# Token-ordered expert table: the largest ranked expert swapped with the smallest between the fourth and the last place

**Profiler page.** One profiled execution on the slowest core, in us unless ns is written; L12 is line 12 of the kernel. 1 busy time (PEld: TensorE's weight loads), 2 busy tenths in 40 slices (PEclk: granted clock), 3 DMA queues, 4 the chain that ended last, 5 costly groups with the idle time before them and its releaser, 6 DMA issues.

```text
span 1544.7 us, 41605 instructions
## 1 busy us (share of the span) xinstructions
PE 1431.5 (93%) x17082; PEld 792.4 (51%) x17083; DVE 569.8 (37%) x1080; ACT 283.6 (18%) x600; POOL 107.0 (7%) x318
## 2 busy tenths in 40 slices
PE   7999999889996999999999999999999998879994
PEld 4777674566643445544545445454454544434542
DVE  1069952243226233333333333233332332213335
ACT  0111211233011311111112111211121111111112
POOL 3200000000000010010010001000010010000000
PEclk9999999898997899999999999999999999989997
DMA  6343332510676895089699697999999999999990
GB/s 215 116 153 113 109 109 75 198 55 1 249 306 285 342 429 252 0 360 428 278 428 424 285 426 305 380 428 426 429 426 424 427 428 427 422 428 426 425 396 34
DMA packets 62596, 458.10 MB, mean 297 GB/s; under 512 B 4196, under 2 KB 6868, under 8 KB 29773
## 3 DMA queue, kind: packets, MB, share of 16 engines
q1 hardware_dynamic: 62314, 457.46, 72.0%
q10 hardware_dynamic: 259, 0.33, 0.1%
HBM read 453.57 MB, written 4.73 MB: 297 GB/s over the span
## 4 chain that ended last, share of the span: by engine, by line
PE 83%; DMA 6%; DVE 4%; issue 3%; ACT 2%; SPq 2%; ACTq 0%; POOLq 0%; POOL 0%; DVEq 0%
PE PS L1211 25%; PE PS L958 14%; PE PS L1272 13%; PE PS L1230 7%; PE PS L1194 6%; DMA SB<-in_w_down_dram 5%; PE PS L931 4%; PE PS L1217 4%; PE PS L1112 3%; PE PS L1000 3%; PE PS L1091 2%; SPq L230 2%; ACT SB L495 1%; DMA SB<-in_state_conv_dram 1%; PE PS L1021 1%
## 5 line engine op out<-in xcount | busy, mean ns | idle before, releaser
L1211 PE MATMUL PS<-SB 128*32 128x256 f32 x7424 | 443.5, 392 | 43.6 <-issue 32.6
L1211 PEld LDWEIGHTS PS<-SB 128*32 128x32 f32 x7424 | 241.3, 113 | 229.6 <-issue 78.3
L847 DVE SCALAR_TENSOR_TENSOR SB<-PS,SB 128x1024 f32<-128x1024 f32 x177 | 194.9, 1101 | 81.0 <-PE PS L1230 81.0
L1272 PE MATMUL PS<-SB 128*32 128x256 f32 x3712 | 212.9, 381 | 5.2 <-DMA SB<-in_w_down_dram 5.2
L958 PE MATMUL PS<-SB 128*128 128x320 f32 x768 | 209.5, 436 | 0.0
L858 DVE TENSOR_SCALAR PS<-PS 128x256 f32<-128x256 f32 x58 | 25.1, 433 | 426.0 <-PE PS L1217 426.0
L958 PEld LDWEIGHTS PS<-SB 128*128 128x128 f32 x768 | 147.3, 192 | 61.3 <-issue 1.6
L1272 PEld LDWEIGHTS PS<-SB 128*32 128x32 f32 x3712 | 114.4, 110 | 85.5 <-issue 9.7
L1230 PE MATMUL PS<-SB 32*128 32x256 f32 (+1 forms) x1416 | 124.2, 420 | 4.0 <-DVE SB L847 3.4
L650 DVE SCALAR_TENSOR_TENSOR SB<-SB 128x350 f32<-128x350 f32 x240 | 118.6, 608 | 0.0
L931 PE MATMUL PS<-SB 128*128 128x128 f32 (+6 forms) x406 | 85.3, 314 | 26.6 <-DVE SB L709 14.1
(11 more groups left out here) (195 smaller groups left out, 912.8 us busy)
## 6 DMA issues: line engine op xcount, KB each, us to landing
SB<-in_w_gate_dram SPq DMA_DIRECT2D x64, 2048.0 KB, 23.2
SB<-in_w_up_dram SPq DMA_DIRECT2D x64, 2048.0 KB, 28.4
SB<-in_w_down_dram SPq DMA_DIRECT2D x64, 2048.0 KB, 30.6
SB<-in_w_in_dram SPq DMA_DIRECT2D x14, 2048.0 KB, 8.0
SB<-in_w_pw_dram SPq DMA_DIRECT2D x2, 2048.0 KB, 11.1
SB<-in_w_att_o_dram SPq DMA_DIRECT2D x2, 2048.0 KB, 7.6
SB<-in_w_out_dram SPq DMA_DIRECT2D x2, 2048.0 KB, 8.7
SB<-rev_bias SPq DMA_DIRECT2D x1, 2048.0 KB, 8.0
```

What stands on the lines that cost most here:

```text
L847: dve.scalar_tensor_tensor(y, ps, gcol[:, tt:tt + 1], y, ALU.mult, ALU.add).then_inc(sem("yadd"), 1)
L1211: ins = pe.matmul(PS[32 * q:32 * q + 32, bank, 0:256], xg[:, c % 2, c // 2, :], buf[:, c, 256 * q:256 * q + 256], start=(c == 0), stop=False)
L1272: ins = pe.matmul(PS[32 * n:32 * n + 32, 2, 256:512], hT[:, ck % 2, ck // 2, :], WD[par][:, ck, 256 * n:256 * n + 256], start=(ck == 0), s ...
```

**Old kernel.**

| what | value |
|---|---|
| time, median of 3 (lowest to highest) | 1545.5 us (1544.93 to 1545.99) |
| profiled execution: its own time, and its span | 1546.41 us, 1544.7 us |
| PE busy | 1431.5 us (93%) |
| PE weight load busy | 792.4 us (51%) |
| DVE, ACT, POOL busy | 569.8 us (37%), 283.6 us (18%), 107.0 us (7%) |
| DMA moved | 458.10 MB, mean 297 GB/s |
| chain that ended last, by engine | PE 83%, DMA 6%, DVE 4%, issue 3% |
| largest DMA piece of that chain | in_w_down_dram, 5% |

**Computes.**

```python
def moe(x, w_router, b_router, w_gate, b_gate, w_up, b_up, w_down, b_down):
    logits = (x @ w_router + b_router).astype(jnp.float32)      # 32 experts
    top_val, top_idx = lax.top_k(logits, TOP_K)                 # TOP_K = 4
    gate = jax.nn.softmax(top_val, axis=-1).astype(x.dtype)
...
    def expert_block(args):
        xe, e = args
        gt = jnp.minimum(xe @ w_gate[e] + b_gate[e], SWIGLU_LIMIT)
        up = jnp.clip(xe @ w_up[e] + b_up[e], -SWIGLU_LIMIT, SWIGLU_LIMIT)
        h = gt * jax.nn.sigmoid(SWIGLU_ALPHA * gt) * (up + 1.0)
        return h @ w_down[e] + b_down[e]
...
    return jnp.zeros_like(x).at[sorted_tok].add(y_assign)       # sum of the chosen experts, by gate
```

**Change tried.** It rewrites two entries of the table `above_at`. The last place gets `above` = 1 (the most tokens after the forced expert 0), and place 3 gets `above` = 30 (the fewest tokens before the forced expert 1). Every other place keeps its expert, and the same 58 blocks are worked through. VectorE runs one more memset of 32 values.

```diff
             link(dve.memset(above_at[:, 1:2], float(E - 1)))
-            link(dve.memset(above_at[:, E - 1:E], float(E - 2)))
+            link(dve.memset(above_at[:, E - 1:E], 1.0))
+            link(dve.memset(above_at[:, 3:4], float(E - 2)))
```

**Forecast.** TensorE (16.25 us a block) and weight loads (29.5 us a place) were taken as two close limits of the expert stage; +97.5 us at the last place and −65.5 us at the front gave +32 us, 1577.5 us, range 1571 to 1585 us.

**Effect.** New time over old: 1.0204, so slower.

The changed kernel takes 1577.18 us (median of 4, 1574.86 to 1581.02) against 1545.74 us (median of 4, 1544.93 to 1546.01): a ratio of 1.0204, 95% interval 1.0184 to 1.0225, so about 31.5 us slower. The profiled execution took 1581.02 us, with a span of 1579.3 us, 34.6 us over the span before; it was the slowest of the four.

What follows compares the result with a forecast made beforehand.

Steps and rivals of the forecast that it cites:

- +97.5 us behind the last load: Last place of the expert stage: seven blocks instead of one take 97.5 us more, with the DMA idle beside them.
- −65.5 us at the front: Places 2 to 6: place 6 ends its fourth block near 712 us instead of 777.4 us, 65.5 us earlier.
- The forecast of +32 us: Whole kernel: 97.5 us more at the last place less 65.5 us gained at the front, 32 us slower.
- new waits: Places 2 to 6: of the 97.5 us taken out at place 3, 32 us go to waits for weights.
- late waits: Between 1260 and 1404 us: 24 us of old waits for weights, expected to be kept.
- The order of events repeats behind place 6: From place 6 on: buffers fill again as before, and events repeat in order, 65.5 us earlier.
- The strongest way to the other side: Single blocks at the front fed in time, early loads removing 24 us of late waits: 1521 us; faster given 4%.
- The rival: Last place: the loss is its seven blocks with no load beside them; posed for the experiments, no chance given.

**Why the prediction was right.**

- **The main cause.** The experts take their turns in 32 places, each in blocks of 32 token slots, and the kernel is slower because the large one at the front (seven blocks at place 3) is what hid the loads of the small places behind it. There are two sets of weight buffers, so a place's weights can load only once the place two before it has read its own; a place takes 29.5 us to load, and a one-block place is worked off in 16.25 us. With the seven-block expert gone from place 3, places 2 to 5 are one block each, and TensorE waits 24.6 us for weights before the end of place 6, where it waited for none; the matmuls there also took 12.3 us longer, at a mean granted clock of 0.93 instead of 1.00. Halving the loads of places 2 to 7 in the changed kernel gave 1547.2 us, the time of the kernel before (ratio 0.9993 [0.998, 1.0006]), with the seven blocks still at the end; the same halving in the kernel before changed nothing (0.9988 [0.997, 1.0005]).
- **The sum: +97.5 us behind the last load, −65.5 us at the front.** The first term, six more blocks at the last place, holds: each took 16.25 us, and the DMA is idle beside them. The second, what the front gives back of the 97.5 us taken out of it, was 62.9 us in the profiled pair. Place 6 was forecast to end near 712 us and ended at 714.6 us, because the loads ran nearly 3 us later: place 4's last down weights ended their wait at 604.8 us, not 602 us, and the next two places followed at the forecast 29.5 us each (663.8 us for place 6). About half a microsecond of this is a later start of the stage (508.44 against 507.96 us). Most of the rest fits the loads of place 5, which were issued from 569.3 us on: by 604.84 us the DMA had moved 38.7 MB since 508 us (400 GB/s in the windows), 0.9 MB more than places 2 to 4 need, and at 426 GB/s that is an estimated 2.1 us. No run took them away alone, so this isn't shown. With place 3 made small and the seven blocks at place 16, place 6 ended at 711.3 us in its profile, with a stage that began at 505.2 us. The forecast of +32 us stands beside +34.6 us in the profiled pair and about +31.5 us in the ratio of all executions.
- **The waits were put too high.** The prediction gave all 32 us lost at the front to new waits, and read 24 us of late waits in the kernel before. The views show 24.6 and 16.1 us; most of the rest is matmuls at the lower clock, which the prediction doesn't name. The sum came out all the same because the loads ran without a pause (425 GB/s) up to place 6: what a slow group of matmuls took there, the next wait gave back in the main.
- **The order of events repeats behind place 6.** The prediction said that from there on everything comes in the same order, only earlier. It did: the pairs of places from place 8 to place 30 begin 62.8 to 62.9 us earlier than before, except two (61.2 and 61.8 us) behind a pair whose first gate matmuls ran slower than before. The four blocks of place 6 are long enough for both buffer sets to fill, and from a full pair of sets the rest runs as it did, its old waits for weights behind place 24 included. (From 686 to 706 us the DMA moved 204 GB/s, half of its pace: it had run out of free buffers.) That the steps agree to 0.1 us is partly luck: the first gate matmuls of a pair take 3.66 or 5.35 us, and the profiled pair had them alike at all places from 8 to 30 but 22, 24 and 26, while the run with the large expert at place 16 had 5.35 us at only five.
- **The strongest way to the other side** was that the single blocks at the front would be fed in time and the loads that no longer stop would take away the 24 us of late waits. Both halves fail: the front starves, and the late waits stay (15.0 us behind place 24, where it was 16.1 us), since a lead is lost whenever both buffer sets are full. With the large expert at place 16, which also let the loads run ahead, they were 14.7 us.
- **The rival, that seven blocks last are costly in themselves,** fell. With one block last as before, a small expert at place 3 and the large one at place 16, the kernel still took 1574.9 us, 1.0178 [1.0154, 1.0202] of the time before. With the large one last and a four-block expert at place 3 it took 1564.3 us, 1.0113 [1.0088, 1.0139]: part of the front's supply given back, part of the loss gone, and what is left has about the size of the added waits for weights (32.5 us in its profile against 16.1 us before).
- **The pace of the loads.** 12.58 MB each 29.5 us is 426 GB/s, and the windows of the changed kernel show 425 to 433 GB/s in the stretches in which TensorE waits for weights. The Trainium skill, "DMA: Bandwidth & Descriptors", section "Where 436 GB/s comes from", puts the fabric ceiling at about 435 GB/s, and the trace agrees with that; the same place says that between HBM and SBUF the HBM side binds, near 358 GB/s for a core (half of what it gives for the two cores of a stack). By that a place would take 35.1 us (an estimate from that figure), and there the measurement decides: these loads come from HBM, with one core at work, at 426 GB/s.

**What to carry to other kernels.**

Where weights of fixed size are loaded ahead for work of uneven size, a long item is worth only the load time that the short items next to it lack, and only as far as the buffers reach: of the 97.5 us of extra blocks, place 3 turned 34.6 us into hidden loads (in the profiled pair), and the last place none. So put the long items where the queue is busy and the items behind them are short, look in the windows for stretches with TensorE busy throughout and 0 GB/s (slack thrown away) beside stretches with full DMA and a waiting TensorE (slack lacking), and remember that a lead is reset each time all buffers fill. To find out which end of a swap costs, move one end alone, and halve the load under suspicion in both versions.

**What the runs showed of the hardware.**

Behind waits for weights TensorE often ran at a lower clock. Starved places of the kernel after, in order of time (start us, length us, what, idle before and its releaser):

```profile
581.23 1.93 PE L1212 MATMUL PS<-SB 128*32 128x256 f32 x32 [1.98 <-issue]
...
624.41 3.59 PE L1212 MATMUL PS<-SB 128*32 128x256 f32 x32 [2.87 <-DMA SB<-in_w_up_dram]
639.25 1.93 PE L1212 MATMUL PS<-SB 128*32 128x256 f32 x32 [2.96 <-DMA SB<-in_w_gate_dram]
644.15 2.85 PE L1212 MATMUL PS<-SB 128*32 128x256 f32 x32 [2.96 <-DMA SB<-in_w_gate_dram]
```

A group of 32 matmuls takes 1.93, 2.85 or 3.59 us, and the windows of these groups show a granted clock of 1.00 (at 639.25 us), 0.65 (at 644.15 us) and 0.52 (at 624.41 us): part of the time TensorE ran at the lower of its two levels, 1.2 instead of 2.4 GHz. The length of the wait doesn't tell which: two waits of 2.96 us stand before 1.93 and 2.85 us. The Trainium skill, "TensorE: Matmul & The Clock Gate", section "HAM oscillation — how this bites in real kernels", tells of waits for DMA between short bursts of matmuls that throw TensorE back to half rate; the trace agrees in part, as some bursts behind such waits ran at full rate. Up to place 6 the loads set the pace, so a slow group there mostly fills time that would have been a wait. The same two levels show where no weight is missing: the first gate matmuls of a pair of places, behind 2.0 us of issue, take 3.66 us (at 1409.95 us, granted clock 1.00) or 5.35 us (at 1111.90 us, 0.68), and there the 1.7 us are on the chain.
